# The third block's first half in another order, and the state-space decay factor loaded by direction into three places

## The diff under test

In the begin stage the first row waits for each lesser part of the input by itself in place of all eight, and the stores of the start states are placed between the loads of the last weight pieces. The order of the rows in the third block is changed: the 16 z rows come first, then 4 gate rows, the 8 r rows, 2 gate rows, the 24 convolution rows and the other gate rows, so that the context stage has 20 rows (24 before), the gate stage 10 (10) and the levels stage 26 (22). In the context stage a row is placed between the transposes and the wait for the weighted tiles; in the gate stage the steps of the softplus are cut up by rows; in the levels stage one row comes before the first round. In the state-space stage `e` has three places instead of one for both directions; each load brings one direction of one chunk, and the first three are loaded in the GLA stage. The tile `tmp` moves onto `core.sumsq2`.

```diff
@@ stage_third_begin @@
         jobs += [("lrdt3", 0, "copy", z[Z3["lr"]:Z3["lr"] + 96], None)]
-        rows_ = Rows(nc, core, s, feed, h, ps[:, 0:2], jobs)
+        lesser = s.sem("lesser")
+        rows_ = Rows(nc, core, s, feed, h, ps[:, 0:2], jobs, ready=lesser)
         root, full = s.sb("root", [P, T]), s.sb("full", [P, DT])
...
         gates = LogGates(nc, core, s, s, ps[:, 6:8].rearrange("p a (b c) -> p (a b) c", c=CTX), CTX, CTX, b)
-        (summed, ready, meaned, inverted, rooted, scaled, cut, lesser, v_free, loaded, picked, diffed, exped, weighted,
+        (summed, ready, meaned, inverted, rooted, scaled, cut, v_free, loaded, picked, diffed, exped, weighted,
          turned, copied, product_, freed) = (s.sem(n) for n in (
-             "summed", "ready", "meaned", "inverted", "rooted", "scaled", "cut", "lesser", "v_free", "loaded",
+             "summed", "ready", "meaned", "inverted", "rooted", "scaled", "cut", "v_free", "loaded",
              "picked", "diffed", "exped", "weighted", "turned", "copied", "product", "freed"))
...
                 rows_.sync(sp, 99)
-                feed.load(sp, feed.index("v3", 7) + feed.cut + feed.deep)
+                feed.load(sp, feed.index("v3", 3) + feed.cut + feed.deep)
                 rows_.all_stored(sp)
                 for n in range(8):
+                    if n % 2 == 0:
+                        feed.load(sp, feed.index("v3", 4 + n // 2) + feed.cut + feed.deep - 1)
                     sp.wait_ge(freed, n + 1)
                     sp.dma_start(dram["start"][n], start[:, n % 2]).then_inc(stored[n % 2], 16)
+                feed.load(sp, feed.index("v3", 7) + feed.cut + feed.deep)
                 for n in range(2):
...
                 nc.tensor.matmul(ps[:, 5], core.ones[:], core.sumsq2[:], start=True, stop=True).then_inc(summed, 1)
-                pe.wait_ge(lesser, DT)
                 rows_.tensor(pe, 2)
@@ Softplus @@
-    def vector_last(self, dve):
+    def vector_last(self, dve, between=None):
         v, p = self.nc.vector, self.parts
...
             done(v.tensor_scalar(series, series, 2.0 / odd, None, ALU.add))
+            if between is not None:
+                between(odd)
         done(v.tensor_tensor(series, series, u, ALU.mult))
@@ StepSizes @@
-    def vector_last(self, dve):
-        self.soft.vector_last(dve)
+    def vector_last(self, dve, between=None):
+        self.soft.vector_last(dve, between)
         v, cum, chunk = self.nc.vector, self.cum, self.chunk
@@ stage_third_context @@
+        def behind(n):
...
+            return early + 1 + (many - early - 2) * (n // 2) // 4
...
         with nc.Block() as block:
...
                 for n in range(8):
-                    rows_.sync(sp, early + (many - early) * (n + 1) // 8 if n < 7 else many + 1)
+                    rows_.sync(sp, behind(n) + 1 if n < 7 else many + 1)
                     sp.wait_ge(saved, n + 1)
...
                     g, d = n // 2, n % 2
-                    rows_.tensor(pe, early + (many - early) * (n + 1) // 8)
+                    if n == 0:
+                        rows_.tensor(pe, early + 1)
                     if d == 0:
...
                             last.then_inc(turned, 1)
+                    rows_.tensor(pe, behind(n) + 1)
                     pe.wait_ge(weighted, 2 * n + 2)
...
                     last.then_inc(product_, 1)
+                rows_.tensor(pe, many)
...
                 for n in range(8):
-                    rows_.scalar(act, early - 1 + (many - early + 1) * (n + 1) // 8 if n < 7 else many + 1)
+                    rows_.scalar(act, behind(n))
                     act.wait_ge(product_, n + 1)
...
                     a.activation(out[:, n % 2], ps[:, 6 + n % 2], ACT.Copy).then_inc(saved, 1)
+                rows_.scalar(act, many + 1)
...
                     g, d = n // 2, n % 2
-                    rows_.vector(dve, early - 1 + (many - early + 1) * (n + 1) // 8 if n < 7 else many + 1)
+                    rows_.vector(dve, behind(n))
                     if d == 0:
...
                                         ).then_inc(weighted, 1)
+                rows_.vector(dve, many + 1)
@@ stage_third_gates @@
                 gates.tensor(pe, 0)
-                rows_.tensor(pe, many // 2)
+                rows_.tensor(pe, 3)
                 gates.tensor(pe, 1)
...
                 sizes.scalar(act)
-                rows_.scalar(act, many // 2)
+                rows_.scalar(act, many - 4)
                 gates.scalar(act, 1)
-                rows_.scalar(act, many // 2 + 2)
+                rows_.scalar(act, many - 3)
                 act.wait_ge(sizes.summed, 2)
...
                 gates.vector_sum(dve, 0)
-                rows_.vector(dve, many // 2)
+                rows_.vector(dve, 2)
+                sizes.vector_last(dve, lambda odd: rows_.vector(dve, {7: 4, 3: 5}.get(odd, 0)))
                 gates.vector_bias(dve, 1)
-                sizes.vector_last(dve)
-                rows_.vector(dve, many // 2 + 1)
+                rows_.vector(dve, many - 4)
                 gates.vector_sum(dve, 1)
-                rows_.vector(dve, many - 1)
+                rows_.vector(dve, many - 2)
                 sizes.vector_copies(dve)
@@ stage_third_levels @@
         def upto(i):
-            return many * (i + 1) // len(rounds)
+            return min(many * (i + 1) // len(rounds) + 1, many)
...
                 products(0, k, q)
+                rows_.tensor(pe, 1)
                 for i in range(len(rounds)):
@@ stage_third_gla @@
                 ssm.load_start(sp, 0)
-                ssm.load_e(sp, 0, 0)
+                for n in range(3):
+                    ssm.load_e(sp, 0, n)
                 rows_.all_stored(sp)
@@ SsmLoads @@
         self.dram, self.b, self.c, self.x, self.seg, self.states, self.e = dram, b, c, x, seg, states, e
-        self.bc_in, self.s_in, self.e_in = (s.sem(n) for n in ("bc_in", "s_in", "e_in"))
+        self.bc_in, self.s_in = (s.sem(n) for n in ("bc_in", "s_in"))
+        self.e_in = [s.sem(f"e_in{n}") for n in range(3)]
         self.x_in = [s.sem(f"x_in{n}") for n in range(2)]
...
-    def load_e(self, sp, g, c):
+    def load_e(self, sp, g, n):
...
         by = self.dram["ecum"].rearrange("(d g j k) t -> d g k j t", d=2, g=4, j=4)
-        for d in range(2):
-            for k in range(2):
-                sp.dma_start(self.e[half(k), d], spread(by[d, g, k, :, c * P:(c + 1) * P], 64)).then_inc(self.e_in, 16)
+        c, d, place = n // 2, n % 2, (8 * g + n) % 3
+        for k in range(2):
+            sp.dma_start(self.e[place][half(k)], spread(by[d, g, k, :, c * P:(c + 1) * P], 64)
+                         ).then_inc(self.e_in[place], 16)
@@ stage_third_ssm @@
         xdt, xw = s.sb("xdt", [P, 2, 4, 512]), s.sb("xw", [P, 3, 512])
-        cb, tri, tmp = s.sb("cb", [P, 2, 4, P]), s.sb("tri", [P, 2, P]), s.sb("tmp", [P, 512])
+        cb, tri, tmp = s.sb("cb", [P, 2, 4, P]), s.sb("tri", [P, 2, P]), core.sumsq2
         y, xg, z = s.sb("y", [P, 4, T]), s.sb("xg", [P, 2, T]), s.sb("z", [P, 2, T])
...
-                def load_e(g, c):
-                    if 4 * g + c:
-                        sp.wait_ge(read, 8 * g + 2 * c)
-                    loads.load_e(sp, g, c)
+                def load_e(g, n):
+                    sp.wait_ge(read, 8 * g + n - 2)
+                    loads.load_e(sp, g, n)
...
                     load_cum(g, 4)
+                    load_e(g, 3)
                     load_cum(g, 5)
-                    load_e(g, 1)
+                    load_e(g, 4)
                     load_cum(g, 6)
+                    load_e(g, 5)
                     load_cum(g, 7)
...
                     dense.sync_gates(sp, pieces_by(g, 1, 0))
-                    load_e(g, 2)
+                    load_e(g, 6)
+                    load_e(g, 7)
                     dense.sync_gates(sp, pieces_by(g, 1, 1))
...
                         load_cum(g + 1, n)
-                    load_e(g, 3)
                     for n in range(2, 4 if g < 3 else 0):
...
                         load_start(g + 1)
-                        load_e(g + 1, 0)
+                        for n in range(3):
+                            load_e(g + 1, n)
                 for j in range(2, 4):
...
                     dve.wait_ge(inter_ready, 4 * g + c + 1)
-                    dve.wait_ge(e_in, 64 * (4 * g + c + 1))
+                    m = 8 * g + 2 * c
+                    dve.wait_ge(e_in[m % 3], 32 * (m // 3 + 1))
                     if c == 0 and g:
                         dve.wait_ge(dense.lesser, DT + 4 * g)
-                    v.tensor_tensor(part, by_channel(ps[:, 2 + 2 * (c % 2)]), e[:, 0], ALU.mult).then_inc(read, 1)
+                    v.tensor_tensor(part, by_channel(ps[:, 2 + 2 * (c % 2)]), e[m % 3], ALU.mult).then_inc(read, 1)
+                    m += 1
+                    dve.wait_ge(e_in[m % 3], 32 * (m // 3 + 1))
                     if c == 0 and g:
...
                         dve.wait_ge(added, 4 * g + c)
```

(25 more changed lines are left out.)

## The computation

```python
def _ssd_scan(x, bm, cm, a, s0):
    """Chunked Mamba-2 SSD, forward order.
    x (B,L,G,E,P) already scaled by dt; bm,cm (B,L,G,N); a (B,L,G,E) = dt*A <= 0; s0 (B,G,E,N,P)."""
    out_dtype = bm.dtype
    f32 = jnp.float32
    xc, bc, cc, ac = (_chunks(t.astype(f32), SSM_CHUNK) for t in (x, bm, cm, a))
    mask = jnp.tril(jnp.ones((SSM_CHUNK, SSM_CHUNK), bool))[None, :, :, None, None]

    def step(S, inp):
        xi, bi, ci, ai = inp
        cum = jnp.cumsum(ai, axis=1)
        seg = cum[:, :, None] - cum[:, None, :]
        Lm = jnp.exp(jnp.where(mask, seg, -jnp.inf))
        cb = jnp.einsum('btgn,bsgn->btsg', ci, bi)
        y = jnp.einsum('btsg,btsge,bsgep->btgep', cb, Lm, xi)
        y = y + jnp.einsum('btgn,bgenp->btgep', ci, S) * jnp.exp(cum)[..., None]
        S_new = jnp.exp(cum[:, -1])[..., None, None] * S + jnp.einsum(
            'bsgn,bsge,bsgep->bgenp', bi, jnp.exp(cum[:, -1:] - cum), xi)
        return S_new, y

    S_fin, y = lax.scan(step, s0, (xc, bc, cc, ac))
    return _unchunks(y).astype(out_dtype), S_fin
...
def _mixer(parts, lp, init, conv_fn):
    q, k, v, r, lr_f, lr_b, z, xs, bm, cm, dt_f, dt_b, gate_a, gate_b = parts
    ...
    o_a, st_af, st_ab = _bidir(_gla_scan, (gq, gk, gv, lg_f), (gq, gk, gv, lg_b), init[0], init[1])
    o_a = rms_norm_3(o_a, lp['gla_norm_w']) * jax.nn.silu(r).reshape(Bn, L, GLA_HEADS, GLA_DV)
    y_a = o_a.reshape(Bn, L, GLA_V) @ lp['w_pa']
    ...
    o_b, st_bf, st_bb = _bidir(_ssd_scan, (x_f, sb, sc, a_f), (x_b, sb, sc, a_b), init[2], init[3])
    ...
    merged = jax.nn.sigmoid(gate_a) * y_a + jax.nn.sigmoid(gate_b) * y_b
    return merged @ lp['w_out'], (st_af, st_ab, st_bf, st_bb)
```

## Baseline

| what | us |
|---|---|
| time, median of 3 | 3721.44 (3718.33 to 3726.27) |
| the profiled execution: time, and span of its trace | 3718.18, 3716.4 |
| TensorE busy (share of the span) | 3298.9 (89%) |
| VectorE busy | 2121.9 (57%) |
| ScalarE, GpSimd busy | 1254.8, 1364.1 |
| one load of `ecum` (128 KB), issue to landing, median | 4.4 |
| one load of `cum` (512 KB), issue to landing, median | 6.3 |

### Its profile

How to read it: one execution, slowest core, us unless ns; L and a number is a source line. 1 busy time by engine, 2 the same in 40 slices (tenths; PEclk the granted TensorE clock), 3 DMA queues, 4 the chain that set the end, 5 groups by cost and what they waited for, 6 DMA issues and landing times. The chain is left out here.

```text
span 3716.4 us, 44731 instructions
## 1 busy us (share of the span) xinstructions
PE 3298.9 (89%) x17800; PEld 2639.8 (71%) x17800; DVE 2121.9 (57%) x2515; ACT 1254.8 (34%) x1906; POOL 1364.1 (37%) x625
## 2 busy tenths in 40 slices
PE   7989998999998899988999798887988767789997
PEld 5767776888766678866888576656876546668885
DVE  6375965889755574345656546547974675531112
ACT  4223443323244323233323332333432444332222
POOL 3323443444332234343444333225631222234442
PEclk9989998999999999999999899988999978899998
DMA  3213353464332256353343223322224545422322
GB/s 113 85 57 119 112 182 126 159 235 163 111 124 83 93 137 170 126 172 124 127 164 114 97 86 109 119 88 89 94 99 136 156 139 150 126 82 90 104 84 69
DMA packets 237262, 447.06 MB, mean 120 GB/s; under 512 B 59792, under 2 KB 119888, under 8 KB 230272
## 3 DMA queue, kind: packets, MB, share of 16 engines
q1 hardware_dynamic: 229984, 433.73, 35.8%
q10 hardware_dynamic: 7072, 10.49, 0.7%
HBM read 394.78 MB, written 49.37 MB: 120 GB/s over the span
## 5 line engine op out<-in xcount | busy, mean ns | idle before, releaser
L356 POOL TENSOR_TENSOR third_feed_lo<-third_feed_raw,third_feed_hi 128x1024 fp32r<-128x1024 f32 (+3 forms) x191 | 444.5, 2330 | 894.0 <-ACT third_feed_hi L349 871.2
L356 POOL TENSOR_TENSOR second_feed_lo<-second_feed_raw,second_feed_hi 128x1024 fp32r<-128x1024 f32 (+3 forms) x182 | 406.1, 2232 | 663.5 <-ACT second_feed_hi L349 634.3
L356 POOL TENSOR_TENSOR first_feed_lo<-first_feed_raw,first_feed_hi 128x1024 fp32r<-128x1024 f32 (+4 forms) x182 | 396.3, 2181 | 598.8 <-ACT first_feed_hi L349 589.0
L273 PE MATMUL shared_ps<-third_h_hi,third_feed_hi 128*128 128x512 f32 (+1 forms) x776 | 328.6, 423 | 71.7 <-DVE third_h_lo L2982 19.2
L274 PE MATMUL shared_ps<-third_h_lo,third_feed_hi 128*128 128x512 f32 (+1 forms) x776 | 315.6, 407 | 0.0
L275 PE MATMUL shared_ps<-third_h_hi,third_feed_lo 128*128 128x512 f32 (+1 forms) x776 | 314.7, 406 | 0.0
L349 ACT ACTIVATE third_feed_hi<-third_feed_raw 128x1024 fp32r<-128x1024 f32 (+3 forms) x191 | 190.8, 1000 | 291.1 <-PE ffn_low L275 79.1
L349 ACT ACTIVATE second_feed_hi<-second_feed_raw 128x1024 fp32r<-128x1024 f32 (+3 forms) x182 | 173.9, 956 | 209.7 <-PE ffn_low L275 70.8
L273 PEld LDWEIGHTS shared_ps<-third_h_hi,third_feed_hi 128*128 128x128 f32 (+1 forms) x776 | 154.6, 199 | 120.8 <-issue 62.1
L273 PE MATMUL mixer_acc<-first_h_hi,first_feed_hi 128*128 128x512 f32 x544 | 225.1, 414 | 12.4 <-DVE first_h_lo L428 7.4
L349 ACT ACTIVATE first_feed_hi<-first_feed_raw 128x1024 fp32r<-128x1024 f32 (+4 forms) x182 | 168.5, 929 | 191.5 <-PE mixer_acc L275 64.0
(11 more groups left out here) (765 smaller groups left out, 8025.9 us busy)
## 6 DMA issues: line engine op xcount, KB each, us to landing
third_feed_raw<-in_stream SPq DMA_DIRECT2D x156, 512.0 KB, 3.5
second_feed_raw<-in_stream SPq DMA_DIRECT2D x130, 512.0 KB, 3.4
first_feed_raw<-in_stream SPq DMA_DIRECT2D x120, 512.0 KB, 3.3
ffn_ada_w<-in_w_ada SPq DMA_DIRECT2D x48, 1024.0 KB, 5.3
shared_seg<-scratch_cum SPq DMA_DIRECT2D x32, 512.0 KB, 6.3
scratch_gates<-mixer_gate ACTq DMA_DIRECT2D x32, 256.0 KB, 2.1
mix_gin<-scratch_gates SPq DMA_DIRECT2D x32, 256.0 KB, 3.1
shared_spare<-scratch_ecum SPq DMA_DIRECT2D x64, 128.0 KB, 4.4
```

The source lines that it names most:

```text
L273: nc.tensor.matmul(out, w_hi, x_hi, start=start, stop=False)
L356: eng.tensor_tensor(self.lo[:, p % self.cut, :n], self.raw[:, p % self.deep, :n], self.hi[:, p % self.cut, :n].bitcast(F32), ALU.subtract) ...
```

## Expected

TensorE was taken to set the pace, its waits being what can be won. First half 6 + 8 + 13 + 6 + 7 = 40 us plus 15 us state space made 55, taken as about 47: 3674 us, between 3640 and 3704.

## Measured

| | before | after |
|---|---|---|
| time, median of 4 | 3719.89 us (3714.45 to 3726.27) | 3661.55 us (3658.34 to 3661.95) |
| the profiled execution: time, span | 3718.18, 3716.4 | 3661.24, 3659.3 |
| TensorE busy | 3298.9 (17800 matmuls) | 3286.9 (17800 matmuls) |

What follows compares the result with a forecast made beforehand.

Steps and rivals of the forecast that it cites:

- two halves: Third block's first half, counted at 40 us, and the state-space stage, counted at 15 us.
- Begin stage, 14 us counted: Begin stage: 6 of TensorE's 19.2 us wait for the lesser input parts, and 8 of 8.5 us on start states, go.
- this pacing: Begin stage: VectorE makes the eight lesser parts over 8.8 us and paces early products, so only 6 of 19.2 us counted.
- Context stage, 13 us counted: Context stage: a row between the transposes and each even wait removes 13 of 19.7 us before the weighted products.
- Gate stage, 6 of 7.4 us counted on one row: Gate stage: the softplus chain cut up by rows, ending on plainer tiles, saves 6 of 7.4 us.
- Levels stage, 7 of 13.2 us counted: Levels stage: a first row fills the wait for the first exponential, saving 7 of 13.2 us.
- TensorE's own work stays: First half of the third block: rows only move between stages, so TensorE's own work is unchanged.
- State-space stage, 15 us counted for the factor in time: State-space stage: ending VectorE's 52.0 us factor wait feeds TensorE's 15.8 us wait before the state products; 15 us counted.
- the way to the other side: SyncE queue: factor loads ahead of cum loads delay them by 4.4 us landing; 53 us lost, 3734 us; slower chance 0.05.
- The discount of the sum from 55 to 47 us: Whole change: such waits come back in part at the next limit, so about 47 of 55 us was taken.

## Review

### Why the prediction's time held, and one of its two halves did not

The main cause of the 58 us is the reorder of the third block's first half, in which TensorE waits less. With the decay factor put back as before and the first half as after the change, the kernel took 0.9829 of the time of the kernel before (3661.66 us), against 0.9841 (3661.55 us) with the whole change. Its three main parts, each undone alone: the begin stage put back costs 17 us (3682.47 us), the places of the rows in the context stage 18 us (3685.03 us), the order and number of the rows 11 us (3677.05 us), each by its ratio to the kernel before and known to about 9 us. That is 46 of the 58 us, as far as parts undone one at a time may be added; the places in the gate and levels stages were not undone alone.

Point by point:

- **Begin stage, 14 us counted: right, and a little more came.** The first row was to follow the lesser parts of the input tile by tile (6 us), and the start states were no longer to wait behind weight loads (8 us). The traces show 8.2 us (19.2 to 11.0) and 8.5 us (8.5 to no row), and the stage 17.3 us shorter. The first products were to be slowed by VectorE, which makes the lesser parts; of the 11.0 us left, 10.4 are one wait, so that this pacing cost 0.6 us.
- **Context stage, 13 us counted: right in kind, too small.** A row between the transposes and the wait was to hide the wait for the weighted tiles. That wait, 19.7 us, is gone; the placing alone is worth 21.1 us of the stage, because without it the wait for ScalarE's silu ahead of the first transposes grows as well, from 3.6 to 10.1 us.
- **Gate stage, 6 of 7.4 us counted on one row: wrong.** The softplus chain cut up by rows was to shorten the wait for the tanh that bends the tiles. It doubled, to 14.7 us, and with the old order of the rows put back it is 14.6, so it is the new places in this stage that do it and not the order. The longest of these waits, 8.6 us, ends on a tanh that stands on ScalarE behind the second half of the log gates; ScalarE waits 10.3 us for VectorE's part of that half, 7.0 before, and VectorE now does the softplus chain ahead of it. What the stage gained, 3.8 us, comes from its other waits: the 6.7 us before the transposes of the step sizes are gone, and the barrier behind it fell from 7.4 to 3.2 us.
- **Levels stage, 7 of 13.2 us counted: right, and a little more came.** A first row was to fill the wait for the first exponential. The stage's wait fell to 4.7 us, and the barrier behind it from 7.1 to 3.1 us. With the old order of the rows put back both barriers take 7.1 us: a stage that ends on convolution rows, with VectorE's steps behind the last product, keeps TensorE waiting longer than one that ends on plain tanh rows. The prediction had no term for barriers.
- **"TensorE's own work stays": right for the number of matmuls (17800 both times), wrong by 14.6 us for their time.** From the begin stage to the merge its busy time fell from 932.2 to 917.6 us. The granted clock rose where waits went: in the begin stage from 0.88 to 0.93, in the context stage from 0.91 to 0.95, in the levels stage from 0.95 to 0.98 of full speed. The Trainium skill, "TensorE: Matmul & The Clock Gate", Part 1, says that the throttled state is the default and activity releases it; the trace agrees, with those clocks beside 228.0 and 180.9 us of time outside products. Undoing the places in the context stage alone shows it for one stage: the same 556 products took 139.3 us at 0.92 of full clock, and 135.9 us at 0.95 with the new places. A wait taken away so gave back some busy time besides.
- **State-space stage, 15 us counted for the factor in time: wrong, it was nothing.** VectorE's wait for the factor did go, from 52.0 to 5.9 us. The step that failed first is what this wait was to feed: TensorE's 15.8 us before the state products, a wait whose row names no releaser. They are 12.4 us after the change, and 14.2 with the reloads of the factor left out altogether. What VectorE's wait fed were TensorE's waits for VectorE's evictions of the branch products and for its read of the last chunk, 20.3 us of which went. Against that, TensorE's wait for x rose from 13.4 to 27.0 us and that for the masked tiles from 11.2 to 22.1, and ScalarE's for cum from 41.7 to 56.6. With the reloads left out these three are 13.9, 13.6 and 38.7 us, and the stage 29.1 us shorter; so the earlier factor was worth time, and its loads took it. The prediction named this path as the way to the other side, with a loss of 53 us in place of the gain; it just cancelled the gain. It had the size from the 4.4 us in which a factor load lands, and that is not what holds a cum load up: what does is the wait for VectorE's read at which the factor's load stands in the queue.

How the queue holds them is seen in the waits of SyncE at the factor's loads, in the state-space stage before:

```profile
SPq L3722 <- DVE ssm_tmp L4270: 27.6, 10, 6.9
```

and after:

```profile
SPq L3740 <- DVE sumsq L4294: 39.6, 9, 9.1
```

For 12 us more the queue stands still for a read of VectorE, with cum and x loads behind it. The Trainium skill, "DMA: Bandwidth & Descriptors", in its section "Anatomy of one DMA — SWDGE (gpsimd) path", says that DMA engines do not wait on semaphores and that such a wait happens on the issuing sequencer before dispatch; these rows of SyncE agree. The other waits of the queue in this stage fell by about as much, so what counts is where it now stands still. The second group shows it (start, us, engine, line, what). Before, two cum loads go out 2.4 us apart:

```profile
2987.73 2.73 SPq L3711 DMA_DIRECT2D shared_seg<-scratch_cum  x2
```

After, a pair of factor loads stands between them and waits for the read:

```profile
2933.28 0.38 SPq L3728 DMA_DIRECT2D shared_seg<-scratch_cum  x1
2942.22 2.14 SPq L3740 DMA_DIRECT2D ahead_e<-scratch_ecum  x2
2944.41 0.61 SPq L3728 DMA_DIRECT2D shared_seg<-scratch_cum  x1
```

The second goes out 11.1 us after the first, 9.5 us after its buffer came free, and ScalarE waits 8.6 us for it. It follows the factor's pair at once, though a factor load takes 5.3 us (median) to land. Over the four groups, the twelve cum loads behind a moved factor load went out 38.4 us in all after the last product that reads their buffer, against 5.0 before; for the first and third of each group, ScalarE waited 16.2 us where it had waited none, which is more than the whole rise of its wait. Their landing took 0.9 us longer each, their issue came 4.0 us later: it is mostly the turn in the queue.

With x it is otherwise. The timeline of the queue where TensorE waits longest for it, 16.2 us until 2985.2 us, shows what stands ahead of the x load at the turn of a group:

```profile
2964.88 6.54 SPq L3728 DMA_DIRECT2D shared_seg<-scratch_cum  x4
...
2979.67 1.05 SPq L3719 DMA_DIRECT2D ahead_x<-scratch_xbc  x2
```

Four cum loads, two state loads, six factor loads and four gate loads are issued first, in 14.8 us. But before the change there were eight factor loads, and 18.1 us, at the same turn. Counted from the last product of the group before, the x load goes out at 13.6, 13.0 and 13.5 us at the three turns, and at 17.5, 10.5 and 23.5 us before: on the whole no later. TensorE comes to it sooner, at 16.7, 2.4 and 14.8 us in place of 23.7, 7.2 and 27.1, as VectorE no longer holds it up. With the factor's reloads left out TensorE comes as soon, and the x load goes out at 10.8, 5.0 and 11.4 us: so the factor's loads do keep x from following. With the cum reloads left out instead, the kernel took 3624.27 us and the state-space stage 354.3 us in place of 397.5. How much of that is the turn in the queue and how much the transfers' own time stays open.

So the sum came out near by luck, as two errors stand against each other: the first half gave 58.4 us where 40 were counted (waits that were named and undersized, barriers, and the clock), and the state-space stage gave nothing where 15 were. The discount of the sum from 55 to 47 us for waits that come back was wrong for the first half, where what came back (6.1 and 7.3 us on the bending tanh in the context and gate stages) was less than what went besides, and too small for the state-space stage, where all did.

### What to carry to other kernels

Independent work placed between the production of an operand and the wait for it was worth the whole wait in the context stage (19.7 us), and on TensorE some of the clock besides; in the gate stage, where the order of VectorE's steps changed with it, the wait doubled. A stage should end on the work with the shortest tail behind its last product (a barrier of 3.1 us in place of 7.1). Before a load is moved forward, look at what it overtakes in its queue: if the engines wait for several streams of the same queue, an earlier place for one is a later place for the others, and an experiment that leaves the loads out shows what is to be won. The engine with the longest wait (52 us here) need not be the one whose wait ends last.

### What was not expected of the hardware

The issue of a transfer is not of one length: by the last timeline above four cum loads of 512 KB took 6.54 us of SyncE's queue when issued in a row at the turn of a group (0.43, 0.58, 3.91 and 1.49 us), against a median of 0.60 us over all 32 of that kernel and of 0.51 us before the change. And with the same number of matmuls TensorE was busy 14.6 us less, at a higher granted clock, when it waited less.
